# The gate projection of the second attention in twelve parts between its heads

### What is the reference?

```python
def stick_breaking_mixer(h, k, v, norm_g, w_in, q_g, w_out):
    qg = rmsnorm(h, norm_g) @ w_in                # [256, 1024] @ [1024, 2048]
    gate = qg[..., SB_WIDTH:]
    q = rmsnorm(qg[..., :SB_WIDTH].reshape(bsz, s, SB_HEADS, SB_HEAD_DIM), q_g)   # 16 heads of 64
    ...
    for blk in range(s // SB_BLOCK):              # 2 blocks of 128 rows
        z = jnp.einsum('bhtd,bhsd->bhts', q[:, :, q0:kend], k[:, :, :kend]).astype(jnp.float32)
        log_keep = jnp.where(strict, jax.nn.log_sigmoid(-z), 0.0)
        suffix = lax.cumsum(log_keep, axis=3, reverse=True) - log_keep
        weights = jnp.where(strict, jnp.exp(jax.nn.log_sigmoid(z) + suffix), 0.0)
        outs.append(jnp.einsum('bhts,bhsd->bhtd', weights.astype(v.dtype), v[:, :, :kend]))
    ...
    return (o * jax.nn.silu(gate)) @ w_out
```

### Which lines change?

TensorE, ScalarE and VectorE leave the gate out of the common projection. `gate_part` issues the 96 products of the gate in pieces into banks 6 and 7: 24 before the transposes of the last queries' chunk, 8 in each of heads 0 to 2, and 6 in each of heads 4 to 11, which makes twelve parts. ScalarE's Silu of each half of the gate stands at the end of heads 2 and 11, and the table for exponentials and logarithms is loaded again behind each. The rounding and subtraction of the four units of the output projection, three of which stood inside the projection, now stand in heads 1, 4, 8 and 12.

```diff
+        SPLIT_AT = [1, 4, 8, 12]
+        SILU_AT = [2, 11]
...
-            project(["qk", "qk", "v", "v", "qk", "qk", "gate", "gate"], used_b, AT_KV, projb_act, projb_dve,
-                    qkTb_ps, qkTb_ready, sq_b, v_b, gate_b,
+            project(["qk", "qk", "v", "v", "qk", "qk"], used_b, AT_KV, projb_act, projb_dve,
+                    qkTb_ps, qkTb_ready, sq_b, v_b,
...
+            def gate_silu(c):
+
+                act.wait_ge(used_b, AT_KV + 12 + 2 * c + 2)
+                for t in range(TT):
+                    act.activation(gate_b[:, t, 512 * c:512 * c + 512], banks[6 + t][:, :], ACT.Silu,
+                                   scale=rs[:, 4, t:t + 1]).then_inc(gate_ready, 1)
+                act.preload_act_table_set("natural_log_exp_and_others")
...
-                if h == 3:
-                    hi(H_SOUT + 3)
+                if h in SPLIT_AT:
+                    hi(H_SOUT + SPLIT_AT.index(h))
+                if h in SILU_AT:
+                    gate_silu(SILU_AT.index(h))
...
+            lo(H_KV + 15)
...
             def take(h):
                 dve.wait_ge(ob_ps, h + 1)
-                dve.wait_ge(projb_act, 16)
+                dve.wait_ge(gate_ready, 2 if h < SB_HEADS // 2 else 4)
...
-                if h == 4:
-                    lo(H_SOUT + 3)
+                if h - 1 in SPLIT_AT:
+                    lo(H_SOUT + SPLIT_AT.index(h - 1))
...
+                if before_last is not None:
+                    before_last()
                 if pend is not None:
                     turn_qk(pend)
...
+            def gate_part(c, first, last):
+
+                for n in range(first, last):
+                    i, t, k, part = n // 24, n % 24 // 12, n % 12 // 3, n % 3
+                    u = AT_KV + 12 + 2 * c + i
+                    h = SPLIT.index(u)
+                    if n % 24 == 0:
+                        pe.wait_ge(lo_w, h + 1)
+                        pe.wait_ge(lo_turned2, 2 * i + 2)
+                    if c == 1 and n == 0:
+                        pe.wait_ge(gate_ready, 2)
+                    kt = 4 * i + k
+                    a = (hT2_lo if part == 2 else hT2_hi)[:, kt, P * t:P * t + P]
+                    w = cols(ring_r[:, b_slot(u), :] if part == 1 else w_hi(h), 4)[:, k, :]
+                    ins = pe.matmul(banks[6 + t][:, :], a, w, start=kt == 0 and part == 0,
+                                    stop=kt == KT - 1 and part == 2)
+                    if n % 24 == 23:
+                        ins.then_inc(used_b, 1)
+
-            project(["qk", "qk", "v", "v", "qk", "qk", "gate", "gate"], multiply,
-                    projb_act, projb_dve, qkTb_ps, qkTb_ready, qk_b)
-            pe.wait_ge(projb_act, 16)
+            project(["qk", "qk", "v", "v", "qk", "qk"], multiply,
+                    projb_act, projb_dve, qkTb_ps, qkTb_ready, qk_b, before_last=lambda: gate_part(0, 0, 24))
+            pe.wait_ge(projb_act, 12)
...
             for h in range(SB_HEADS):
                 if h + 2 < SB_HEADS:
                     scores(h + 2)
+                if h < 3:
+                    gate_part(0, 24 + 8 * h, 32 + 8 * h)
+                if 4 <= h < 12:
+                    gate_part(1, 6 * (h - 4), 6 * (h - 3))
                 suffix(h)
                 if h >= 2:
                     outputs(h - 2)
                 if h == 12:
+                    pe.wait_ge(gate_ready, 4)
                     turn(6, lambda n: (o_ready, SB_HEADS // 2), halves=(0,))
```

More of the change, by code:

```diff
@@ L321, in two_blocks @@
             "o_ready"))
-        out_stored = sem("out_stored")
+        out_stored, gate_ready = sem("out_stored"), sem("gate_ready")
         rs_ready, hss_ready, hrs_ready, hssb_ready, hrsb_ready, rsd_ready, rsy_ready = map(sem, (
@@ L563, in _, with project @@
             hi(3, of=WeightsA)
-            def project(kinds, used, at, c_act, c_dve, t_ps, t_ready, sq, v, gate, turned_to, i, h0=0,
+            def project(kinds, used, at, c_act, c_dve, t_ps, t_ready, sq, v, turned_to, i, h0=0,
                         of=WeightsB):
                 j = 0
-                n_v = n_g = 0
+                n_v = 0
                 act.wait_ge(rs_ready, i + 1)
@@ L591, in project @@
                                .then_inc(c_act, 1)
-                        elif kind == "v":
+                        else:
                             act.activation(v[:, t, 512 * n_v:512 * n_v + 512], bank[:, :], ACT.Identity,
                                            scale=rs[:, i, t:t + 1]).then_inc(c_act, 1)
[L595 to L598, removed]
                     n_v += kind == "v"
-                    n_g += kind == "gate"
                     if pend is not None:
@@ L603, in project @@
                         pend = None
-                    if i == 0 or c < len(kinds) - 1:
-                        hi(h0 + 2 * c + 5, of=of)
+                    hi(h0 + 2 * c + 5, of=of)
                     if i == 0 and c == 2:
@@ L617, in _ @@
             project(["qk", "qk", "v", "qk", "qk", "v"], used_a, 0, proj_act, proj_dve, qkT_ps, qkT_ready,
-                    sq_a, v_a, None, [(qT_a[:, 0:4, :], gq[:, 0:1]), (kT_a[:, 0:4, :], None),
+                    sq_a, v_a, [(qT_a[:, 0:4, :], gq[:, 0:1]), (kT_a[:, 0:4, :], None),
                                       (qT_a[:, 4:8, :], gq[:, 1:2]), (kT_a[:, 4:8, :], None)], 0, of=WeightsA)
@@ L1381, in _ @@
                 link(dve.tensor_copy(mask3[:, at:at + P], C("strictmask")))
-            project(["qk", "qk", "v", "v", "qk", "qk", "gate", "gate"], projb_act, projb_dve,
+            project(["qk", "qk", "v", "v", "qk", "qk"], projb_act, projb_dve,
                     qkTb_ps, sq_b, qk_b, hss_b, hrs_b, hssb_ready, hrsb_ready, H_KV)
+            lo(H_KV + 15)
             def softplus(h):
@@ L1498, in bias_rows, with project @@
                           start=True, stop=True).then_inc(u_ps, 1)
-            def project(kinds, multiply, c_act, c_dve, t_ps, t_ready, qk):
+            def project(kinds, multiply, c_act, c_dve, t_ps, t_ready, qk, before_last=None):
                 j = 0
```

### Where does the old version spend its time?

One profiled execution on the slowest core, in us unless ns is written; L12 is line 12 of the kernel. 1 busy time (PEld: TensorE's weight loads), 2 busy tenths in 40 slices (PEclk: granted clock), 3 DMA queues, 4 the chain that ended last, 5 costly groups with the idle time before them and its releaser, 6 DMA issues.

```text
span 940.9 us, 12794 instructions
## 1 busy us (share of the span) xinstructions
PE 841.8 (89%) x5060; PEld 650.3 (69%) x5060; DVE 427.9 (45%) x715; ACT 375.1 (40%) x576; POOL 99.6 (11%) x118
## 2 busy tenths in 40 slices
PE   3899998969998788885999999959998999899997
PEld 2688677855555454444999887848876888577775
DVE  2666454341110011107288755675549645443552
ACT  2564353112212222025355645634446545533341
POOL 0023010000000000000000057450000303000000
PEclk9899678989999898895899999959999999755999
DMA  8775100598999999993155522203553556200111
GB/s 311 208 250 200 58 1 1 217 423 342 421 422 422 422 421 423 421 404 124 64 175 183 206 92 90 90 0 135 194 176 136 185 195 192 97 0 1 46 45 45
DMA packets 63341, 184.34 MB, mean 196 GB/s; under 512 B 10452, under 2 KB 12738, under 8 KB 51010
## 3 DMA queue, kind: packets, MB, share of 16 engines
q1 hardware_dynamic: 62734, 183.39, 51.8%
q10 hardware_dynamic: 564, 0.36, 0.1%
HBM read 182.67 MB, written 1.07 MB: 195 GB/s over the span
## 4 chain that ended last, share of the span: by engine, by line
PE 71%; DMA 13%; DVE 8%; ACT 4%; POOL 2%; issue 2%; SPq 1%; DVEq 0%; POOLq 0%; ACTq 0%
DMA ring<-in_w_down 12%; PE bank L1479 11%; PE bank L1481 11%; PE bank L1480 11%; PE bank L1695 4%; PE bank L1731 3%; PE bank L1732 2%; PE bank L1733 2%; PE bank L1557 2%; PE bank L1674 2%; PE bank L1904 2%; DVE ring_r L976 2%; PE bank L1893 2%; PE bank L1718 1%; PE bank L1855 1%
## 5 line engine op out<-in xcount | busy, mean ns | idle before, releaser
L976 DVE TENSOR_TENSOR ring_r<-ring,ring_r 128x2048 fp32r<-128x2048 f32 x72 | 165.5, 2321 | 46.5 <-ACT ring_r L545 46.3
L1479 PE MATMUL bank<-ring_r 128*128 128x512 f32 x352 | 144.3, 410 | 11.5 <-DVE hT_r L985 6.8
L545 ACT ACTIVATE ring_r<-ring 128x2048 fp32r<-128x2048 f32 x72 | 136.7, 1914 | 41.9 <-PE bank L1481 38.4
L1480 PE MATMUL bank<-ring_r 128*128 128x512 f32 x352 | 140.4, 399 | 0.0
L1481 PE MATMUL bank<-ring_r,hT_r 128*128 128x512 f32 x352 | 140.3, 399 | 0.0
L1479 PEld LDWEIGHTS bank<-ring_r 128*128 128x128 f32 x352 | 68.3, 194 | 27.9 <-issue 8.8
L1481 PEld LDWEIGHTS bank<-ring_r,hT_r 128*128 128x128 f32 x352 | 68.1, 193 | 15.0
L1480 PEld LDWEIGHTS bank<-ring_r 128*128 128x128 f32 x352 | 68.3, 194 | 13.9 <-issue 0.5
L1695 PE MATMUL bank<-ring,arena 128*32 128x512 f32 x256 | 40.8, 795 | 20.8 <-DMA ring<-in_w_down 18.9
L1731 PE MATMUL bank<-ring_r 128*128 128x256 f32 x192 | 55.2, 287 | 0.1
L891 POOL TENSOR_TENSOR rs<-ss 128x2 f32<-128x2 f32 x6 | 1.5, 244 | 507.1 <-ACT hn L536 507.1
(11 more groups left out here) (276 smaller groups left out, 1470.1 us busy)
## 6 DMA issues: line engine op xcount, KB each, us to landing
ring<-in_w_down SPq DMA_DIRECT2D x32, 1024.0 KB, 17.1
ring<-in_w_up SPq DMA_DIRECT2D x20, 1024.0 KB, 22.9
ring<-in_m_in SPq DMA_DIRECT2D x20, 1024.0 KB, 7.9
ring<-in_w_gate SPq DMA_DIRECT2D x16, 1024.0 KB, 23.0
ring<-in_w_in SPq DMA_DIRECT2D x12, 1024.0 KB, 8.0
arena<-in_w_gate SPq DMA_DIRECT2D x12, 1024.0 KB, 25.4
arena<-in_w_up SPq DMA_DIRECT2D x12, 1024.0 KB, 26.3
ring<-in_m_out SPq DMA_DIRECT2D x8, 1024.0 KB, 5.1
```

What stands on the lines that cost most here:

```text
L545: act.activation(w_hi(h), ring[:, of.slot(of.split[h]), :], ACT.Copy).then_inc(of.hi_ready, 1)
L976: dve.tensor_tensor(ring_r[:, slot, :], ring[:, slot, :], w_hi(h).bitcast(F32), ALU.subtract)\
L1479: pe.matmul(banks[bank0 + t][:, :], a, wh[:, k, :], start=kt == 0, stop=False)
L1480: pe.matmul(banks[bank0 + t][:, :], a, wl[:, k, :], start=False, stop=False)
```

### What were the times without the change?

| what | us |
|---|---|
| median time of 3 runs (lowest, highest) | 942.65 (939.73, 943.36) |
| span of the profiled execution (its mean granted TensorE clock) | 940.9 (0.899) |
| TensorE matmuls busy | 841.8 (89%) |
| VectorE, ScalarE, GpSimd busy | 427.9, 375.1, 99.6 |
| one table load of ScalarE in the second attention | 1.28 |
| chain of waits by engine | PE 71%, DMA 13%, DVE 8%, ACT 4% |

### What did the forecast say?

TensorE was taken to bound this stretch; 793 + 54 + 8 + 5 put the last output matmuls at 860 to 862 us, not 880.4 us: about 19 us saved, less 1 us for a clock dip, giving 925 us (916 to 939 us).

### Did it help?

Change in run time: -1.6%.

| | before | after |
|---|---|---|
| median time, us (4 runs each; lowest, highest) | 943.0 (939.73, 943.59) | 927.76 (925.12, 947.02) |
| ratio of the times, 95% interval | | 0.9841 (0.9812 to 0.987) |
| span of the profiled execution, us (its time, where it was timed) | 940.9 | 927.1 (928.9) |
| mean granted TensorE clock | 0.899 | 0.917 |
| TensorE matmuls busy, us | 841.8 | 824.7 |

One of the four runs after, 947.02 us, was a slow one (mean granted clock 0.897, the others 0.917 to 0.921) and is left out of the ratio; the median of the other three is 926.62 us. The change saves 1.6%, about 15 us.

What follows compares the result with a forecast made beforehand.

Steps and rivals of the forecast that it cites:

- The first scores start 16 us earlier.: Ahead of the attention: with both gate blocks removed as a stage, first scores start near 793 us, not 809 us.
- The attention runs at full clock, since products stand between small matmuls.: Attention heads: granted clock expected at 1.00 as in the state-space stage, a head costing 2.4 us of matmuls.
- Each Silu pair makes TensorE wait about 4 us.: Inside the attention: each Silu pair delays the next head's exponentials and logs, about 4 us of wait twice.
- 1 us taken back for a clock dip behind a Silu wait.: Attention, behind a Silu wait: a clock dip, for which 1 us was taken off the 19 us saved.
- 54 us were forecast: Attention matmuls at full clock: the heads at 2.4 us each and the 72 products at 16.3 us, together 54 us.
- 5 us for the rest: End of the attention: the last heads, the four weight splits moved there and the tail add some 5 us.
- The strongest way to the other side, 960 us with the clock at half throughout.: Attention: clock stays at half, the 72 products cost 33 us, time about 960 us; slower by over 0.5%: 0.10.

### Why was the prediction right in direction and size, and where it missed?

The main cause of the measured 15 us is TensorE's clock in the attention. Before, TensorE waited 1.4 us and 2.6 us at the attention's entrance, its granted clock fell from 1.00 to 0.50 (2.4 to 1.2 GHz), and stayed there for 57 us, until the transposes in head 12, a head taking 4.75 us, although the engine was busy all the time. After, the clock is at 0.50 for 20.4 us only, and a head with six gate products takes 3.9 us. So 72 products, 16.4 us at full clock, lengthened the attention by only 1.5 us, from 71.9 to 73.4 us. What was removed ahead of the attention, 16 us, is the gain. From the end of the queries' products to the last output matmul TensorE is busy 16.6 us less for the same matmuls, and its waits are 2.1 us longer in sum: all of the gain is clock.

Point by point:

- *The first scores start 16 us earlier.* Right: from the end of the queries' products they came after 9.0 us in place of 24.9 us, 16.0 us gained.
- *The attention runs at full clock, since products stand between small matmuls.* Right for 53 of 73 us, but not in the reason. The forecast leaned on a stage of the state-space mixer at clock 1.00, "although engines wait there"; TensorE itself was busy for 4.79 of 5.00 us in it, so it could not show what a wait of 2.7 us does. Products in every head are not what holds the clock. With 20 unread products that fill the waits at the entrance of the kernel before, and with a weight's rounding moved away that made TensorE wait in head 5, heads 0 to 12 ran at full clock without products between them, and that kernel took 919.5 us against 942.9 us. What drops the clock here are waits; what products do is to fill them, and in heads 3 to 11 to bring the clock back. With 46 of the last 48 gate products left out the clock stayed at 0.50 for 39 us behind the first Silu wait, and the kernel took 929.8 us, no less than with all of them (927.8 us). With those 48 as one block in head 7 the heads ahead of the block ran at 0.50, those after it at 1.00, and the time was 936.2 us.
- *Each Silu pair makes TensorE wait about 4 us.* Mis-sized: it waited 2.71 us, twice. The first of the two table loads of a pair had run ahead, while ScalarE waited for the gate's products (at 801.40 us, the Silus at 805.68 us), so only the Silu pair (1.27 us), the load behind it (1.28 us) and the next head's chain counted.
- *1 us taken back for a clock dip behind a Silu wait.* This is the step that failed. The clock fell behind both waits and was at half for 6.8 us from head 3 on and for 13.6 us from head 12 on, 20.4 us in all, which costs about 10.2 us (an estimate: half of the time at half clock). With the Silu replaced by a scaled copy and no table loads, the time at half clock was 3.9 us and the attention took 64.8 us in place of 73.4 us, with TensorE busy 7.7 us less for the same matmuls. The attention was forecast at 68 us and took 73.4 us. By terms, it has 9 us more for the clock than forecast, 3 us more of matmuls (54 us were forecast; 67.0 us busy less the 10.2 us are 56.8 us), and 7 us less of waits (6.4 us in all, where 8 us at the Silus and 5 us for the rest were forecast).
- *The strongest way to the other side, 960 us with the clock at half throughout.* It did not come, but it is near at hand: the clock stays at half in heads 3 to 10 when the gate's products are taken out of them.

Forecast 925 us, measured 927.8 us: the larger loss to the clock was partly made up by the smaller waits, so the closeness of the two numbers is in part luck.

The Trainium skill, "TensorE: Matmul & The Clock Gate", section "What's actually happening", says that the throttled clock is the default state and that activity releases it. Where gate products stand the trace agrees: in the changed kernel the granted clock rose behind the first six of them after the wait. With small matmuls alone it does not: in the kernel before they kept the engine 100% busy for 57.4 us and the clock stayed at 0.50. Here the measurement decides.

The Trainium skill, "ScalarE activation tables: per-element evaluation and per-set limits", section "What a function is on this engine", has two functions in different sets one table load of 1283 ns apart. The trace agrees: 1.28 us for each load around the Silu pairs.

Not shown: from what length on a wait drops the clock. In the attention every wait of 2.6 us or more dropped it (2.62, 2.70, 2.71 and 2.90 us). Of the shorter ones some did (1.26 us in head 5 of the kernel before with its entrance filled, 1.28 us behind the second scaled copy, 1.72 us with 46 gate products left out) and some did not (1.28 us behind the first scaled copy, 1.36 us at the entrance of the kernel before, 1.65 us near the end of the kernel without Silu). Nor is it shown why one of the four runs with the entrance filled took 914.2 us where the others took 932 to 935 us.

Also open is what brings the clock back at the end of the attention. In the kernel before it rose as the eight 128x128 transposes of head 12 ran. In the changed kernel the same eight ran at half clock from 852.50 us on (1.71 us for them, 0.98 us in the kernel before), and the clock rose only at 865.4 us, behind small matmuls. The line of the chain, and the stage behind it:

```profile
852.50 1.71 PE bank L1466 x8
...
854.20:865.40 11.20, 11.20 (x38) 8.81 (x37) 8.50 (x19) 4.53 (x9) 0.00 (x0) 0.50 0.00 1
```

### What carries over to other kernels?

Read the granted clock of a stage before its busy share: an engine that is 100% busy at half clock can take in more work at little cost, if the work also brings the clock back (here 72 products for 1.5 us). Look for the wait at which the clock fell, and first fill or remove that wait; here 20 unread products and one moved rounding gave the kernel before 23 us, more than the whole restructuring gave. When work is moved among small matmuls, count each new wait (a table load, a rounding on another engine) with the stretch at half clock that follows it.

### What did the runs show of the hardware?

The clock of a fully busy TensorE stayed at 0.50 for 57.4 us of small fp32 matmuls in the kernel before:

```profile
813.60:871.00 57.40, 57.40 (x167) 42.48 (x167) 23.83 (x59) 22.50 (x50) 0.00 (x0) 0.50 0.00 0
```

It came back during the eight 128x128 transposes of head 12 there, and behind six products of 512 columns (2.64 us) in head 3 of the changed kernel. One such product alone, in head 7 of the kernel with 46 gate products left out, did not bring it back: that kernel stayed at 0.50 for 39.18 us. The same small matmuls, without a wait, kept a clock of 1.00 for heads 1 to 12 in the kernel before with its entrance filled by 20 unread products and the rounding of heads 3 and 4 moved to heads 12 and 13. The clock is thus a matter of history here: the same stream of instructions ran at 4.75 us a head before or at 2.53 us a head, as the chain of waits of that kernel shows by its pairs of scores:

```profile
822.62 0.63 PE bank L1897 x2
...
825.15 0.63 PE bank L1897 x2
...
827.68 0.63 PE bank L1897 x2
```
